# Near products four slots earlier and far-level products evenly spaced in a transformer trunk's scan

**Profile.** One profiled execution on the slowest core, in us unless ns is written; L12 is line 12 of the kernel. 1 busy time (PEld: TensorE's weight loads), 2 busy tenths in 40 slices (PEclk: granted clock), 3 DMA queues, 4 the chain that ended last, 5 costly groups with the idle time before them and its releaser, 6 DMA issues.

```text
span 2747.4 us, 36296 instructions
## 1 busy us (share of the span) xinstructions
PE 2629.4 (96%) x12848; PEld 2195.4 (80%) x12848; DVE 1691.7 (62%) x2376; ACT 966.5 (35%) x1856; POOL 1152.2 (42%) x788
## 2 busy tenths in 40 slices
PE   7999999999989889999999998999999999999998
PEld 6888788878878678888888877888787888888886
DVE  5378778667756475666656565666436555554556
ACT  5334434443443653233222344111154232223323
POOL 3112332342230036666555641444305665556662
PEclk9999999999999999999999999999999999999999
DMA  6222422432261332112211132332514111111113
GB/s 247 85 70 100 169 108 77 154 128 80 100 227 65 130 123 75 63 62 90 71 61 61 54 139 107 108 107 107 201 52 138 47 59 62 48 46 46 61 46 146
DMA packets 76132, 269.07 MB, mean 98 GB/s; under 512 B 8688, under 2 KB 8688, under 8 KB 72944
## 3 DMA queue, kind: packets, MB, share of 16 engines
q1 hardware_dynamic: 76016, 267.53, 27.1%
HBM read 217.16 MB, written 50.33 MB: 97 GB/s over the span
## 4 chain that ended last, share of the span: by engine, by line
PE 84%; DVE 7%; issue 3%; POOL 3%; ACT 2%; DMA 1%; SPq 0%; POOLq 0%; DVEq 0%; ACTq 0%
PE psum L1189 18%; PE psum L1190 17%; PE psum L1191 17%; PE psum L1720 5%; PE psum L1722 5%; PE psum L1721 5%; PE psum L1386 2%; PE psum L1431 2%; PE psum L1433 2%; PE psum L1432 2%; PE psum L1226 1%; PE psum L1373 1%; PE psum L1246 1%; DVE ada_acc L2581 1%; DVE c_set L2413 1%
## 5 line engine op out<-in xcount | busy, mean ns | idle before, releaser
L1189 PE MATMUL psum<-x_hi,unit 128*128 128x512 f32 x1232 | 484.2, 393 | 5.8 <-DVE x_lo L2413 5.4
L1190 PE MATMUL psum<-x_lo,unit 128*128 128x512 f32 x1232 | 481.5, 391 | 0.0
L1191 PE MATMUL psum<-x_hi,unit 128*128 128x512 f32 x1232 | 481.2, 391 | 0.0
L2413 DVE TENSOR_TENSOR c_set<-c_set,psum 128x512 f32<-128x512 f32 x352 | 233.7, 685 | 354.4 <-PE psum L1191 187.3
L1106 POOL TENSOR_TENSOR unit_sum<-ffn_raw 128x512 f32<-128x512 f32 x200 | 268.2, 1341 | 391.1 <-PE psum L1189 230.2
L2413 DVE TENSOR_TENSOR y<-y,psum 128x512 f32<-128x512 f32 x288 | 193.8, 686 | 159.1 <-PE psum L1722 154.7
L1189 PEld LDWEIGHTS psum<-x_hi,unit 128*128 128x128 f32 x1232 | 232.4, 189 | 61.1 <-ACT c_set L1834 6.2
L1111 POOL TENSOR_TENSOR unit<-unit_sum,unit 128x512 fp32r<-128x512 f32 x200 | 257.6, 1297 | 55.8 <-ACT unit L1834 55.5
L1191 PEld LDWEIGHTS psum<-x_hi,unit 128*128 128x128 f32 x1232 | 232.4, 189 | 48.7
L1190 PEld LDWEIGHTS psum<-x_lo,unit 128*128 128x128 f32 x1232 | 232.4, 189 | 47.6
L1189 PE MATMUL psum<-h_hi,w_hi 128*128 128x512 f32 x624 | 266.3, 427 | 1.3 <-DVE h_lo L2413 1.3
(11 more groups left out here) (303 smaller groups left out, 5290.8 us busy)
## 6 DMA issues: line engine op xcount, KB each, us to landing
ffn_raw<-in_w_ffn_in SPq DMA_DIRECT2D x80, 512.0 KB, 3.5
ffn_raw<-in_w_ffn_out SPq DMA_DIRECT2D x44, 512.0 KB, 4.1
w_raw<-in_w_hgrn_in SPq DMA_DIRECT2D x40, 512.0 KB, 4.7
ada_raw<-in_ada SPq DMA_DIRECT2D x32, 512.0 KB, 3.5
conv_ada_raw<-in_ada SPq DMA_DIRECT2D x32, 512.0 KB, 4.7
units_kept<-stage_unit SPq DMA_DIRECT2D x28, 512.0 KB, 6.1
unit<-units_kept SPq DMA_DIRECT2D x28, 512.0 KB, 4.9
rows_kept<-stage_row SPq DMA_DIRECT2D x12, 1024.0 KB, 8.4
```

The source lines that it names most:

```text
L1189: begin = pe.matmul(out_ap, hi[:, a:b], rhs_hi, start=first, stop=False)
L1190: pe.matmul(out_ap, hi[:, a:b], rhs_lo, start=False, stop=False)
L1191: return begin, pe.matmul(out_ap, lo[:, a:b], rhs_hi, start=False, stop=last)
L2413: V.tensor_tensor(dst, a, b, op).then_inc(S[sem], 1)
```

**Starting point.**

| what | value |
|---|---|
| median of 3 runs | 2747.04 us (2746.82 to 2750.24) |
| profiled execution, its span | 2749.15 us, 2747.4 us |
| mean granted TensorE clock | 0.983 |
| TensorE matmuls busy | 2629.4 us (96%) |
| VectorE busy | 1691.7 us (62%) |
| GpSimd busy | 1152.2 us (42%) |
| ScalarE busy | 966.5 us (35%) |

**Computes.**

```python
def step(s, inp):                      # one chunk of one head and direction
    qc, kc, vc, gc = inp
    cum = jnp.cumsum(gc, axis=2)
    o_inter = jnp.einsum("bhtk,bhkv->bhtv", qc * jnp.exp(cum), s)
    diff = cum[:, :, :, None, :] - cum[:, :, None, :, :]
    decay = jnp.where(mask, jnp.exp(jnp.where(mask, diff, 0.0)), 0.0)
    scores = jnp.einsum("bhtk,bhsk,bhtsk->bhts", qc, kc, decay)
    o = o_inter + jnp.einsum("bhts,bhsv->bhtv", scores, vc)
    last = cum[:, :, -1:, :]
    s_new = jnp.exp(last[:, :, 0, :])[..., None] * s + jnp.einsum(
        "bhsk,bhsv->bhkv", kc * jnp.exp(last - cum), vc)
    return s_new, o
```

**Change tried.** In the branch of the seven heads the slots before the near sets are 25 in place of 29 (15 in place of 19 behind the value transposes), and the far levels' eight sets each have three slots behind them, in place of two and three by turns. The near sets thus begin four slots earlier; the far sets begin at slots 30, 33, 36, 39, 42, 45, 48 and 51 in place of 34, 36, 39, 41, 44, 46, 49 and 51. All that follows keeps its slot.

```diff
                     for part in range(3):
                         v_transposes(hs, part)
                         slots(1)
-                    slots(19)
+                    slots(15)
                     for part in range(2):
                         for _ in near(hs, part, False):
                             slots(1)
                     slots(1)
                     for i in FAR_LEVELS:
                         for part in range(2):
                             level(hs, i, part)
-                            slots(2 + part)
+                            slots(3)
                     slots(3)
```

**Outcome.** New time over old: 1.0119, so slower.

| | before | after |
|---|---|---|
| median | 2746.93 us (4 runs, 2746.64 to 2750.24) | 2779.59 us (4 runs, 2777.73 to 2784.39) |
| ratio, 95% interval | | 1.0119 (1.0101 to 1.0136) |
| span of the profiled execution | 2747.4 us | 2775.9 us |
| all waits of TensorE's matmuls | 108.2 us | 132.5 us |
| TensorE clock at half, in the trace's clock record | 93.3 us | 103.6 us |

The change costs 32.7 us, of which the profiled pair shows 28.5. By the last two lines of the table it is +24.3 us of waits and 10.3 us more at the half clock, in which half of the work is lost, +5.2; together +29.5.

What follows compares the result with a forecast made beforehand. TensorE, 96% busy over the span, was taken as the limit where the change acts. The terms +14 + 0.3 - 9.7 = +4.6 us gave 2751.6; the forecast was 2751.0 us, 2741 to 2757 in 8 of 10 cases.

Steps and rivals of the forecast that it cites:

- The near sets' stop: In heads with a projection, the third near product would wait about 2.3 us for VectorE's pick, behind a 2.88 us decay.
- The count of heads: Six heads with a projection have the long query decay, 6 x 2.3 = +14 us; the remaining one about +0.3 us.
- The far waits: Ahead of the far level products in seven heads: even spacing gives VectorE time and removes most waits, at best -9.7 us.
- No absorption: Later waits, on the key copies and the states, should move along with TensorE rather than absorb the stop; no size given.

**Why the prediction was wrong.**

The change took the kernel from 2746.93 to 2779.59 us (ratio 1.0119). The forecast was 2751.0 us, from 2741 to 2757. The cause of the loss is that the earlier slots run into the order of work of three other engines, so that TensorE gets new stops in each of the seven heads: 15.9 us ahead of the near products, and 8.0 us more than before ahead of the far ones. (A slot is a piece of the next head's projection, about 0.68 us of matmuls, and TensorE's products of the scan stand between slots.) One by one:

- **The near sets' stop: right in kind and size.** The forecast had the third near product wait about 2.3 us for VectorE's pick, whose place is fixed by a query decay that GpSimd's split stretches to 2.88 us. It waits 2.28 us. With GpSimd's split held until after the picks that decay takes 0.68 us, the wait leaves the list, and the changed kernel falls from 2779.59 to 2760.69 us (some 4.6 us of this are shorter waits for the states, which were not part of the stop).
- **The count of heads: one short.** In the first head the query decay has 0.68 us, and the forecast gave that head 0.3 us. But GpSimd's split held VectorE's next instruction there, a key decay of 2.98 us in place of 0.81, and that head's stop is 2.19 us. The kernel before had it too, shown as idle time ahead of the decay (`153.31 0.90 DVE L2611 TENSOR_TENSOR k_all<-k_all,totals_even_b 128x640 f32<-128x640 f32 x1 [2.02 <-issue]`). In all 15.9 us and not 14.3.
- **The far waits: the step that failed.** The forecast took the 9.9 us of waits ahead of the far products (9.7 in the stretch it read) as VectorE's shortage of time at two slots, which even spacing would remove, because the last head, evenly spaced, has none of them. Only the 4.5 us of them for the score copies, in four heads, were VectorE's (its decays there stretched beside GpSimd), and these did go (with the merges put first, 2.8 us of such waits are left, ahead of another product). Of the other 5.4 us, 5.2 were ScalarE's order, as the rows show it: it merges the keys of levels 5 and 6 only after it has evacuated the two halves of the query panel, whose matmuls end at slots 40 and 48. The change moved those levels' first products from slots 44 and 49 to 42 and 48, towards what they wait for: level 6's wait grew from 0.75 to 1.43 us in each of seven heads, by one slot, and level 5 got a new one of 1.10 us. The far waits grew from 9.9 to 17.9 us: +8.0 in place of -9.7, an error of about 18 us and the largest of all. The last head has no such evacuations between its merges, so its even spacing told nothing about theirs. With the merges alone put ahead of the evacuations, the same slots have 3.0 us of far waits, and the kernel takes 2766.49 us.
- **The clock: left out.** Behind a near stop the granted clock fell from 1.00 to 0.50 in three of the seven heads. The profiled execution of the changed kernel has 10.3 us more at half than that of the kernel before, but 6.8 of them lie ahead of the first head, where the kernels are the same; the other 3.4 us, 1.7 us of time, lie in the seven heads. With the near sets alone moved it was 13.4 us more in all and 16.8 from the first head on, with a fall behind five of the stops, and that kernel took 2773.77 us: 15.4 us of waits cost 25.5 us against the kernel before, 6.7 us of the rest by the clock. What the clock costs thus differs much from one profiled execution to the next. The Trainium skill's page "TensorE: Matmul & The Clock Gate" (What's actually happening) has half rate as the default that activity lifts; the trace of the third head agrees, with 1.00 before the 2.28 us stop and 0.50 behind it.
- **No absorption: right.** The later waits, for the states and the key copies, were 13.4 and 10.1 us before and 13.4 and 10.3 after.

The forecast's sum was 14 + 0.3 - 9.7 = +4.6 us. With the sizes that the profile shows, from the first head's projection on, it is 15.9 + 8.0 + 1.7 = +25.6, against 26.5 there in the profiled pair; another 2.0 us arose ahead of it, which the change cannot have caused. The medians are 32.7 us apart, and the profiled pair 28.5; the other 4 us are between executions: the profiled one of the kernel before was 2.2 us above its median, that of the changed kernel 1.9 us below.

That these are the only two sources was tested by taking both away, with the slots as the change has them: 2741.15 us, 0.997 (0.9959 to 0.998) of the kernel before. That is 7.1 us less, about the 6.9 us of its own far waits that the kernel before loses by it too. So neither the place of the near sets nor the even spacing is slow in itself. Two kernels were not run: the even far spacing alone, beside near sets at their old slot, for which the positions at slots 30 and 33 don't exist; and the merges first in the kernel before, so what the even spacing is worth by itself, and that ScalarE set the old 0.75 us waits, is not shown by a run.

**What to carry to other kernels.**

Before a product is moved earlier, list everything that it waits for on every engine, in that engine's program order, with the slot at which each becomes possible: a wait that looks like too little time between two steps may be a fixed event behind which another engine stands, and then even spacing moves the product towards it. A wait that the profile marks "issue" calls for the other engines' timelines around its end. Where TensorE is the limit, price a new stop above its own length, since the clock can fall behind it: here 15.4 us of new waits came with 22.8 us of span.

**What the runs showed of the hardware.**

- A VectorE operation with two inputs in SBUF that starts beside a 2.4 to 2.9 us GpSimd subtraction is held until about that one's end: 128x512 went from 0.68 to 2.88 us, 128x640 from 0.81 to 2.98. With GpSimd away from them they took 0.68 and 0.82. The Trainium skill's page "SBUF — State Buffer" (SBUF: two separate sides) says that GpSimd and a VectorE operation with two SBUF inputs share a port pair as a lock, which the one that starts first keeps for its whole instruction. Six heads agree (in the third GpSimd runs from 354.93 to 357.35, and the decay that starts at 355.03 ends at 357.89); in the first head GpSimd starts at 152.61, the decay behind it at 152.63 still takes 0.68 us, and only the next instruction is held, as if GpSimd took the lock somewhat after its recorded start.
- At the end of a single stop of about 2.28 us, or soon behind it, the granted clock can go to half, though not in every head: it did so behind three, five and six of the seven near stops in the profiled executions of the changed kernel, of the near sets alone and of the merges first. Behind the fourteen stops of 1.10 and 1.43 us in the changed kernel, and as many with GpSimd's split late, it never did. The time at half differs from kernel to kernel (93.3 to 115.7 us) in a way that the length of the waits doesn't order.
